# Half as many forward-transform products for the long convolution, with the even/odd recombination on VectorE

## The chip, the cores and the metric

The kernel runs on one core of one Trainium2 chip. The metric is the time of the program on the device in microseconds. TensorE does matrix products into PSUM (8 banks of 128 x 512 fp32), VectorE (DVE) and ScalarE (ACT) read PSUM and SBUF, GpSimd (POOL) reads SBUF alone, and the DMA queues bring the weights. The engines run side by side and meet at semaphores.

## The reference, cut to what matters

The whole program is two transformer blocks over 512 tokens. The change lies in the second block, in the long convolution of its Hyena part (512 channels, L = 512 tokens):

```python
def _long_conv(u, spec, bias):
    length = u.shape[1]
    uf = u.astype(jnp.float32)
    y = jnp.fft.irfft(jnp.fft.rfft(uf, n=2 * length, axis=1) * spec, n=2 * length, axis=1)[:, :length]
    return (y + uf * bias.astype(jnp.float32)).astype(u.dtype)

def _hyena_gate_conv(u, spec, bias):
    x0, x1, v = jnp.split(u, 3, axis=-1)
    return x0 * _long_conv(x1 * v, spec, bias)
```

Beside it stand a gated linear attention (four heads, `_gla_bidir`, `_gla_output`), whose output is joined with the convolution's before `w_out`, and an MLP after that.

## The kernel before

**Products.** Every fp32 product is made of three: each operand is split into a high part in fp32r (H) and the rest (L), and TensorE adds H x H, H x L and L x H in one PSUM bank. A weight slab is loaded by a DMA of SP's queue into one of three slots, ScalarE writes its high part (`high`, L696), GpSimd the low part (L655), and TensorE then runs the *unit* of the slab: 3 x kt matmuls of 128 x 512, kt being 8 for most stages and 4 for the forward transform. The order of all units is fixed, and each engine's program is written out by hand in that order.

**The forward transform, stage `uu`.** The signal (x1 v, tile `wk`) is transposed to tokens on the partitions (`turn_w`, L1921, one PSUM bank for each 128 tokens), split into `wtH` and `wtL`, and multiplied by a table `k_dft` of cosines and sines: eight units (`uu` 0 to 3 the cosines, 4 to 7 the sines) of four token tiles, 12 matmuls each. The frequencies 0 to 255 are units 0, 1 (4, 5), and those of 2, 3 (6, 7) are the mirrored ones, 512 less or more.

**The products with the filter's spectrum.** `product(k)` on VectorE (L2769) makes the complex product of unit pair k, 4 multiplications and 2 additions of 128 x 512, and for k of 2 and 3 `fold` (L2793) adds and subtracts it with that of k - 2, in place in PSUM. `high_Y` (ACT, L1118) writes the high part YH, `low_Y` (DVE) the rest YL, and semaphore `y_l` counts the YL tiles. The inverse transform (`inverse`, L1955, two slabs) begins when four of the eight are there (pair 0), and goes on to its second half with the fifth to the eighth.

**Order.** All this is woven with the last projections of the Hyena branch (`hyp`, 12 units; units 2 and 3 are gates that only the end of the convolution needs) and with the attention's steps. `WEAVE` gives the order of units: ten `hyp`, then `uu` 0, `uu` 4, `hyp` 2, `uu` 2, `uu` 6, `hyp` 3, `uu` 1, 5, 3, 7. After each `hyp` unit ACT writes the middle tap of the short convolution (`conv_middle`, L1108) and DVE adds the two others (`conv`, L2697, L2698), which frees the bank. `HEAD_STEP`, `TURN_STEP` and the like say at which step of the list an attention step or a transpose is put on each engine; `turn_head` (PE) and `gate_head` (DVE, L2757) finish one attention head each. `own.step` issues an operation of DVE and waits for it to finish, `own.mark` only issues it.

Of the kernel before, what the change touches and what calls it, by code (L numbers as in the profile page):

```python
# [22 lines left out]
ALU = mybir.AluOpType  # L23
# [103 lines left out]
def build(nc, t, out):  # L127
    ctx = ExitStack()
    with ctx:
# [157 lines left out]
        yb = [z(f"yb{i}", 54 + 2 * i, [P, S]) for i in range(2)]  # L287
# [35 lines left out]
        def pairs(even, odd):  # L323
# [36 lines left out]
            Stage("uu", 8, 4, columns(t["k_dft"], kt=4), (5, 6, 3, 4, 2, 7, 0, 1)),  # L360
# [24 lines left out]
        outs, in_bank, made = 0, {}, collections.Counter()  # L385
        parts = [Stage("sa", HT, 2, None), Stage("sb", HT, 2, None, (1, 2, 0))]
        for un in U_:
            if not un.stage.gives(un.i):
                continue
            made_here = [un]  # L390
            if un.stage.name == "sp":
                made_here = [Unit(parts[un.i], i, un.u) for i in range(HT)]
            for one in made_here:
                at[one.stage.name, one.i] = one
                one.out, one.bank = outs, one.stage.ring[made[one.stage.name] % len(one.stage.ring)]
                made[one.stage.name] += 1
# [145 lines left out]
        FILL = [(at[name, i], p) for name, i in WEAVE for p in ((0, 1) if name == "hyp" else (None,))]  # L542
# [3 lines left out]
        PAIR_STEP = [1 + FILL.index((at["uu", HT + k], None)) for k in range(HT)]  # L546
# [22 lines left out]
        CONSTS_IN = 2  # L569
# [111 lines left out]
        def _(act):  # L681
# [538 lines left out]
        def _(pe):  # L1220
# [528 lines left out]
            def spectrum(name, i):  # L1749

                c, un, k = "ab".index(name[1]), at[name, i], 0
                pe.wait_ge(high_done, un.u + 1)
                if un.free:
                    pe.wait_ge(bank_free, un.free)
                for w, a in ((WH, abH), (WH, abL), (WL, abH)):
                    if w is WL:
                        pe.wait_ge(low_done, un.u + 1)
                    for q in range(2):
                        ins = pe.matmul(bank(un.bank), w[un.slot][:, 2 * i + q, :], a[:, c, 2 * (i // 2) + q, :],
                                        start=(k == 0), stop=(k == 5))  # L1760
                        k += 1
                ins.then_inc(spec_done if i < HT - 1 else unit_done, 1)
# [158 lines left out]
            def turn_w(tt):  # L1921
# [6 lines left out]
                for i in range(HT):  # L1928
                    ins = pe.transpose(ps[:, 5 + tt % 2, i * P:(i + 1) * P], wk[:, i, tt * P:(tt + 1) * P], ident[:])
                ins.then_inc(wt_mm, 1)  # L1930

            for s_, (un, part) in enumerate(FILL):
# [13 lines left out]
                if part is None:  # L1946
                    pe.wait_ge(wt_l, HT)
                    if un.bank in (2, 3):
                        pe.wait_ge(gh_scaled, G_HEADS)
                    if un.bank == 7:  # L1950
                        pe.wait_ge(gh_y, G_HEADS)
                    unit(un, wtH, wtL)
# [107 lines left out]
        def _(dve):  # L2060
# [708 lines left out]
            def product(k):  # L2769

                re_un, im_un = at["uu", k], at["uu", HT + k]
                re, im = (tmp[2], tmp[3]) if k >= 2 else (tmp[0], tmp[1])
                ur, us, kr, ks = bank(re_un.bank), bank(im_un.bank), spec[:, COS_AT[k], :], spec[:, SIN_AT[k], :]
                dve.wait_ge(unit_done, re_un.u + 1)
                if k == 0:

                    dve.wait_ge(o_mm, G_HEADS)
                    dve.wait_ge(const_in, CONSTS_IN + 2 * len(UNFOLD))
                own.step(dve.tensor_tensor(re[:], ur, kr, ALU.mult))
                own.mark(dve.tensor_tensor(ur, ur, ks, ALU.mult))  # L2780
                dve.wait_ge(unit_done, im_un.u + 1)
                own.step(dve.tensor_tensor(im[:], us, kr, ALU.mult))
                own.step(dve.tensor_tensor(us, us, ks, ALU.mult))
                dve.tensor_tensor(us if k >= 2 else re[:], re[:], us, ALU.subtract).then_inc(bank_free, 1)
                if k >= 2:
                    taken(re_un)
                    fold(k - 2, 0)
                dve.tensor_tensor(ur if k >= 2 else im[:], ur, im[:], ALU.add).then_inc(bank_free, 1)
                taken(im_un)
                if k >= 2:  # L2790
                    fold(k - 2, 1)

            def fold(k, c):  # L2793

                b, b2 = (bank(n) for n in folded(k)[c])
                own.step(dve.tensor_tensor(b, tmp[c][:], b2, ALU.subtract if c else ALU.add))
                if (k, c) == (PAIRS - 1, 1):
                    for n in range(2):
                        low_Y(k, n)
                dve.tensor_tensor(b2, tmp[c][:], b2, ALU.add if c else ALU.subtract).then_inc(y_t, 1)  # L2800
                dve.wait_ge(y_t, PAIRS * k + c + 1)

            for s_ in range(len(FILL) + 1):
# [3 lines left out]
                if s_ in HEAD_STEP:  # L2807
                    gate_head(HEAD_STEP.index(s_))
                if un and un.stage.name == "hyp":
# [116 lines left out]
def tables():  # L2926
# [16 lines left out]
    dft = np.concatenate([cos_m, sin_m], axis=1)  # L2943
    in_halves = np.concatenate([tt[256 * j + e:256 * (j + 1):2] for e in range(2) for j in range(2)])
    spectrum = np.zeros((2, P, 8, P))
    for c, m in enumerate((cos_m, sin_m)):
        for i in range(4):
            for q in range(2):
                some = in_halves[(2 * (i // 2) + q) * P:(2 * (i // 2) + q + 1) * P]
                spectrum[c, :, 2 * i + q, :] = m[some, i % 2 * P:(i % 2 + 1) * P]  # L2950
# [15 lines left out]
    return {"k_square": f(square), "k_tri": f(tri), "k_rope": f(rope_m), "k_dft": f(dft), "k_inv": f(inverse),  # L2966
# [36 lines left out]
```

## Time and profile before

| what | value |
| --- | --- |
| time, median of 3 runs | 1576.07 us (1575.6 to 1576.08) |
| the profiled execution: its own time | 1575.74 us |
| its span (first to last instruction) | 1573.4 us |
| mean granted TensorE clock | 0.998 |
| TensorE busy | 1554.0 us, 99% of the span |
| VectorE / ScalarE / GpSimd busy | 57% / 39% / 43% |

The profile has one page (busy time, the chain that ended last, the costliest groups) and answers questions of the trace: a timeline of each engine, who waited for whom, the chain in order of time, busy time and granted clock by window. A line such as L1260 is a line of the kernel; where a helper issues for many callers, all of them have its line, and the tiles (`wtH`, `YH`) tell them apart. The start of an operation and its duration are both needed here: on TensorE the matmuls overlap, so that the distance of two starts is the price of one.

### The profile page before, as it was taken

Reading aid. Unit: us, or ns where it says so; the run is one execution under the profiler, and the core shown is the slowest. Engines: PE = TensorE matmul, PEld = TensorE weight load, DVE = VectorE, ACT = ScalarE, POOL = GpSimd, SP = SyncE. Lnnn points to the kernel's source line nnn. Section 1 sums busy time; section 2 is a strip of 40 time slices with the busy share of each in tenths; the row PEclk is TensorE's granted clock in tenths of the full one; section 3 lists DMA queues with packets and bytes.
Section 4 is the critical chain, followed back from the end, with each engine's and each line's share of the span. In section 5 each row is a group of like instructions: output and inputs, shape, how many; then the busy total and the mean of one; then the engine's idle time right before and its main releaser. Section 6 shows DMA issues by size and latency. Waiting matters only on the chain.

```text
span 1573.4 us, 19721 instructions
## 1 busy us (share of the span) xinstructions
PE 1554.0 (99%) x7744; PEld 1255.6 (80%) x7744; DVE 891.3 (57%) x1356; ACT 610.8 (39%) x985; POOL 671.4 (43%) x311
## 2 busy tenths in 40 slices
PE   8999999999999999999999999999999999999998
PEld 6877767788987888888877788888888888888887
DVE  3447685675234568775345825577687772534425
ACT  5624443674444543222222443743333322222223
POOL 3533323354841455555543343244334544444441
PEclk9999999999999999999999999999999999999999
DMA  5532121243641468773333324221243333333331
GB/s 170 173 94 68 54 67 55 81 122 97 182 122 54 135 209 263 242 250 94 97 118 91 91 84 149 67 79 49 63 146 107 94 94 95 103 98 94 94 100 61
DMA packets 268368, 177.23 MB, mean 113 GB/s; under 512 B 8242, under 2 KB 246452, under 8 KB 268021
## 3 DMA queue, kind: packets, MB, share of 16 engines
q1 hardware_dynamic: 254860, 147.20, 31.5%
q10 hardware_dynamic: 12856, 26.66, 4.9%
q0 software_dynamic: 560, 2.12, 0.4%
q8 instruction: 62, 1.02, 0.3%
q14 instruction: 30, 0.24, 0.0%
HBM read 171.70 MB, written 4.25 MB: 112 GB/s over the span
## 4 chain that ended last, share of the span: by engine, by line
PE 94%; DVE 2%; ACT 2%; issue 1%; DMA 0%; SPq 0%; ACTq 0%; DVEq 0%
PE ps L1260 53%; PE ps L1272 12%; PE ps L1286 6%; PE ps L1715 5%; PE ps L1421 3%; PE ps L1435 2%; PE ps L1426 2%; PE ps L1491 1%; PE ps L1477 1%; PE ps L1602 1%; PE ps L1355 1%; PE ps L1582 1%; PE ps L1514 1%; PE ps L1463 1%; PE ps L1500 1%
## 5 line engine op out<-in xcount | busy, mean ns | idle before, releaser
L655 POOL TENSOR_TENSOR WL<-raw,WH 128x1024 fp32r<-128x1024 f32 (+2 forms) x272 | 629.7, 2317 | 875.0 <-ACT WH L696 874.9
L696 ACT ACTIVATE WH<-raw 128x1024 fp32r<-128x1024 f32 (+2 forms) x272 | 276.0, 1015 | 710.7 <-PE ps L1260 485.9
L1260 PE MATMUL ps<-hH,WH 128*128 128x512 f32 x688 | 171.2, 391 | 0.0
L1260 PE MATMUL ps<-hL,WH 128*128 128x512 f32 x688 | 169.9, 389 | 0.0
L1260 PE MATMUL ps<-hH,WL 128*128 128x512 f32 x688 | 169.9, 389 | 0.0
L1260 PEld LDWEIGHTS ps<-hH,WH 128*128 128x128 f32 x688 | 128.4, 188 | 30.3 <-issue 3.9
L1260 PEld LDWEIGHTS ps<-hL,WH 128*128 128x128 f32 x688 | 129.2, 188 | 26.8
L1260 PEld LDWEIGHTS ps<-hH,WL 128*128 128x128 f32 x688 | 129.2, 188 | 26.8
L1272 PE MATMUL ps<-hH,WH 128*128 128x512 f32 x288 | 119.0, 413 | 0.1
L1272 PE MATMUL ps<-hH,WL 128*128 128x512 f32 x288 | 113.0, 392 | 0.0
L1272 PE MATMUL ps<-hL,WH 128*128 128x512 f32 x288 | 112.5, 391 | 0.0
L2306 DVE SCALAR_TENSOR_TENSOR x<-ps,mod,x 128x512 f32<-128x512 f32 x39 | 29.3, 751 | 119.8 <-PE ps L1260 111.1
L2083 DVE TENSOR_TENSOR mL<-tmp,mH 128x512 fp32r<-128x512 f32 x32 | 78.1, 2439 | 7.5 <-ACT mH L1198 7.5
L1272 PEld LDWEIGHTS ps<-hH,WH 128*128 128x128 f32 x288 | 54.1, 188 | 22.3 <-issue 12.3
L1272 PEld LDWEIGHTS ps<-hH,WL 128*128 128x128 f32 x288 | 54.0, 188 | 12.2
L2431 DVE SCALAR_TENSOR_TENSOR ps<-ada_w,cS,ps 128x512 f32<-128x512 f32 x80 | 60.3, 754 | 3.7 <-ACT rc L724 1.4
L1272 PEld LDWEIGHTS ps<-hL,WH 128*128 128x128 f32 x288 | 54.3, 188 | 9.6
L1260 PE MATMUL ps<-mH,WH 128*128 128x512 f32 x216 | 53.9, 392 | 0.0
L1260 PE MATMUL ps<-mL,WH 128*128 128x512 f32 x216 | 53.4, 389 | 0.0
L1260 PE MATMUL ps<-mH,WL 128*128 128x512 f32 x216 | 53.4, 389 | 0.0
L2304 DVE TENSOR_TENSOR x<-ps,x 128x512 f32<-128x512 f32 x32 | 22.1, 689 | 54.4 <-PE ps L1260 28.3
L1260 PEld LDWEIGHTS ps<-mL,WH 128*128 128x128 f32 x216 | 40.6, 188 | 8.5
(587 smaller groups left out, 2786.1 us busy)
## 6 DMA issues: line engine op xcount, KB each, us to landing
raw<-in_w_in_dram SPq DMA_DIRECT2D x64, 512.0 KB, 3.7
raw<-in_w_mlp_dram SPq DMA_DIRECT2D x64, 512.0 KB, 3.9
raw<-in_w_gate_up_dram SPq DMA_DIRECT2D x44, 512.0 KB, 3.9
ada_w<-in_w_ada_dram ACTq DMA_DIRECT2D x40, 512.0 KB, 4.8
raw<-in_w_out_dram SPq DMA_DIRECT2D x16, 512.0 KB, 4.1
raw<-in_w_ckv_dram SPq DMA_DIRECT2D x16, 512.0 KB, 3.9
raw<-in_w_down_dram SPq DMA_DIRECT2D x16, 448.0 KB, 3.8
raw<-in_w_cq_dram SPq DMA_DIRECT2D x8, 512.0 KB, 4.4
```

The source lines that it names most:

```text
L655: pool.tensor_tensor(WL[un.slot][:, 0:s_.kt, 0:n], raw[un.slot][:, 0:s_.kt, 0:n], WH[un.slot][:, 0:s_.kt, 0:n].bitcast(F32), ALU.subtract) ...
L696: act.activation(WH[un.slot][:, 0:s_.kt, 0:n], raw[un.slot][:, 0:s_.kt, 0:n], ACT.Copy).then_inc(high_done, 1)
L1260: ins = pe.matmul(dst, w[un.slot][:, q, 0:m], a[:, q, :], start=(k == 0), stop=(k == 3 * kt - 1))
L1272: ins = pe.matmul(bank(un.bank), w[un.slot][:, q, :], a[:, q, :], start=(q == 0 and e == 0), stop=(q == DT - 1 and e == 2))
L1286: ins = pe.matmul(bank(un.bank), w[un.slot][:, q, :], a[:, q, :], start=(c == 0 and e == 0), stop=(c == kt - 1 and e == 2))
L1421: pe.matmul(bank(b), high_low[e][:, 2 * c + k, tt * P:(tt + 1) * P], wh[:, k, :], start=(c == 0 and e == 0 and k == 0), stop=False)
L1426: ins = pe.matmul(bank(b), high_low[0][:, 2 * c + k, tt * P:(tt + 1) * P], wl[:, k, :], start=False, stop=False)
L1435: ins = pe.matmul(bank(b), high_low[e][:, 2 * c + k, tt * P:(tt + 1) * P], w[:, k, :], start=False, stop=(w is wl and k == 1))
L1715: ins = pe.matmul(bank(into.bank), w[un.slot][:, q, :], a[:, k0 + q, :], start=(not last and e == 0 and q == 0), stop=(last and e == 2 and ...
L2083: return dve.tensor_tensor(dl, src, dh.bitcast(F32), ALU.subtract)
L2306: dve.scalar_tensor_tensor(xm, bank(un.bank), scale(un.i), xm, ALU.mult, ALU.add).then_inc(bank_free, 1)
L2431: own.step(dve.scalar_tensor_tensor(sums, w, by, sums, ALU.mult, ALU.add))
```

## The change

The forward transform by even and odd tokens. For a frequency and its mirrored one, the cosine sums over the even tokens are equal and those over the odd tokens have opposite signs (for the sines the other way round). So the sums over the 256 even and the 256 odd tokens are made once, for 256 frequencies, and the 512 are their sums and differences. The eight units `uu` of 12 matmuls become four, `us`, of 12: each makes the even half in one bank and the odd half in another, from a slab that holds half a plane of the table `k_spec` (already there for the filter's transform). `k_dft` falls away. `turn_w` picks every second token. ScalarE copies three of each four results to SBUF (`keep_spectra`) and takes over the scaling of `wk` by the bias. VectorE makes the sums, the differences, all 16 multiplications and the rest in `first_products` and `second_products`. `WEAVE` runs all four `us` units ahead of `hyp` 2 and 3; the step of the last head moves by one on TensorE and into `first_products` on VectorE; `conv` of `hyp` 3 moves into `second_products`. The first half of the inverse transform takes its slabs' high parts first.

```diff
-WEAVE = ([("hyp", i) for i in HYP_FIRST] + [("uu", 0), ("uu", 4), ("hyp", 2), ("uu", 2), ("uu", 6), ("hyp", 3)]
-         + [("uu", i) for i in (1, 5, 3, 7)])
+WEAVE = [("hyp", i) for i in HYP_FIRST] + [("us", i) for i in range(4)] + [("hyp", i) for i in HYP_LAST]
+UU_BANK = {0: 5, 4: 6, 2: 3, 6: 4, 1: 2, 5: 0, 3: 7, 7: 1}
...
-            Stage("uu", 8, 4, columns(t["k_dft"], kt=4), (5, 6, 3, 4, 2, 7, 0, 1)),
+            Stage("us", 4, 4, lambda i: t["k_spec"][1 - i % 2][:, 4 * (i // 2):4 * (i // 2) + 4, :], gives=lambda i: False),
...
-        O_STEP, HEAD_STEP, TURN_STEP = (14, 19), (16, 17, 21, 23), (17, 17, 18, 18)
+        O_STEP, HEAD_STEP, TURN_STEP = (14, 19), (16, 17, 21, 22), (17, 17, 18, 18)
+        US_COPIED = (HT + 3, HT + 6)
...
+            def keep_spectra(un):
+
+                p, sines = un.i // 2, un.i % 2 == 0
+                first = 4 * sines + p
+                act.wait_ge(spec_done, 2 * (HT - 1) + un.i + 1)
+                act.activation(us[p][1 if sines else 0][:], bank(UU_BANK[first]), ACT.Copy).then_inc(wt_h, 1)
+                if sines:
+                    act.wait_ge(unit_done, un.u + 1)
+                    act.activation(us[p][2][:], bank(UU_BANK[first + 2]), ACT.Copy).then_inc(wt_h, 1)
...
+                if un and un.stage.name == "us":
+                    keep_spectra(un)
                 if un:
                     high(un.u + SLOTS)
...
+                if un is at["us", 3]:
+                    for c in range(HT):
+                        act.activation(wk[:, c, :], wk[:, c, :], ACT.Identity, scale=vcol("hyena_bias_2", c))
+                if un is at["hyp", 2]:
+                    high_Y(0)
                 if un is at["hyp", 3]:
-                    high_Y(0)
-                if un is at["uu", 1]:
                     act.wait_ge(gh_y, G_HEADS)
...
-                    ins = pe.transpose(ps[:, 5 + tt % 2, i * P:(i + 1) * P], wk[:, i, tt * P:(tt + 1) * P], ident[:])
+                    ins = pe.transpose(ps[:, 5 + tt % 2, i * P:(i + 1) * P], wk[:, i, MEM * (tt % 2) + tt // 2:MEM * (tt % 2 + 1):2], ident[:])
...
+            def half_spectra(un):
+
+                pe.wait_ge(high_done, un.u + 1)
+                pe.wait_ge(wt_l, HT)
+                pe.wait_ge(bank_free, un.free)
+                for e in range(2):
+                    b, k = UU_BANK[4 * (un.i % 2 == 0) + un.i // 2 + 2 * e], 0
+                    if b in (2, 3):
+                        pe.wait_ge(gh_scaled, G_HEADS)
+                    if b == 7:
+                        pe.wait_ge(gh_y, G_HEADS)
+                    for w, a in ((WH, wtH), (WH, wtL), (WL, wtH)):
+                        if w is WL:
+                            pe.wait_ge(low_done, un.u + 1)
+                        for q in (2 * e, 2 * e + 1):
+                            ins = pe.matmul(bank(b), w[un.slot][:, q, :], a[:, q, :], start=(k == 0), stop=(k == 5))
+                            k += 1
+                    ins.then_inc(unit_done if e else spec_done, 1)
...
-                begin(at["inv", e])
-                inverse(e, 0, 0)
-                inverse(e, 2, 1)
+                un = at["inv", e]
+                pe.wait_ge(high_done, un.u + 1)
+                pe.wait_ge(bank_free, un.free)
+                for n, (w, a) in enumerate(((WH, YH), (WH, YL), (WL, YH))):
+                    if w is WL:
+                        pe.wait_ge(low_done, un.u + 1)
+                    for q in (0, 2):
+                        for j, b in enumerate((5 + e, 3 + e)):
+                            pe.matmul(bank(b), w[un.slot][:, 4 * j + q, :], a[:, 4 * e + q, :],
+                                      start=(n == 0 and q == 0), stop=False)
...
+            def sums(p):
+
+                c0, c2 = bank(UU_BANK[p]), bank(UU_BANK[p + 2])
+                dve.wait_ge(wt_h, US_COPIED[p])
+                dve.wait_ge(unit_done, at["us", 2 * p + 1].u + 1)
+                own.mark(dve.tensor_tensor(c0, us[p][0][:], c2, ALU.add))
+                own.step(dve.tensor_tensor(c2, us[p][0][:], c2, ALU.subtract))
...
+            def sine_sum(p):
+
+                own.step(dve.tensor_tensor(us[p][3][:], us[p][1][:], us[p][2][:], ALU.add))
+                own.mark(times(us[p][4][:], us[p][3][:], p, SIN_AT))
+                own.step(times(us[p][3][:], us[p][3][:], p, COS_AT))
+
+            def sine_difference():
+
+                own.step(dve.tensor_tensor(us[1][2][:], us[1][2][:], us[1][1][:], ALU.subtract))
+                own.mark(times(us[1][1][:], us[1][2][:], 3, SIN_AT))
+                own.step(times(us[1][2][:], us[1][2][:], 3, COS_AT))
+
+            def folds(p):
+
+                c0, c2, s0, s2 = (bank(UU_BANK[k]) for k in (p, p + 2, 4 + p, 6 + p))
+                dve.wait_ge(bank_free, at["uu", 4 + p].out + 1)
+                dve.tensor_tensor(s0, tmp[0][:], s2, ALU.add).then_inc(bank_free, 1)
+                dve.tensor_tensor(s2, tmp[0][:], s2, ALU.subtract).then_inc(y_t, 1)
+                dve.tensor_tensor(c0, tmp[1][:], c2, ALU.subtract).then_inc(bank_free, 1)
+                if p == PAIRS - 1:
                     for n in range(2):
-                        low_Y(k, n)
+                        low_Y(p, n)
+                dve.tensor_tensor(c2, tmp[1][:], c2, ALU.add).then_inc(y_t, 1)
...
+            def first_products():
...
+                dve.wait_ge(wt_h, US_COPIED[0] - 1)
+                sine_sum(0)
+                sums(0)
+                own.mark(times(s0, c0, 0, COS_AT))
+                own.mark(times(c0, c0, 0, SIN_AT))
+                own.step(dve.tensor_tensor(s2, s2, us[0][1][:], ALU.subtract))
+                gate_head(3)
+                own.mark(times(tmp[3][:], c2, 2, COS_AT))
+                own.mark(times(c2, c2, 2, SIN_AT))
+                own.mark(times(tmp[2][:], s2, 2, COS_AT))
+                own.step(times(s2, s2, 2, SIN_AT))
+                own.mark(dve.tensor_tensor(tmp[0][:], s0, us[0][4][:], ALU.subtract))
+                own.step(dve.tensor_tensor(tmp[1][:], c0, us[0][3][:], ALU.add))
+                dve.tensor_tensor(s2, tmp[3][:], s2, ALU.subtract).then_inc(bank_free, 1)
+                dve.tensor_tensor(c2, c2, tmp[2][:], ALU.add).then_inc(bank_free, 1)
+                folds(0)
+
+            def second_products():
...
+                dve.wait_ge(wt_h, US_COPIED[1] - 1)
+                sine_sum(1)
+                sine_difference()
+                sums(1)
+                own.mark(times(s2, c0, 1, COS_AT))
+                own.step(times(c0, c0, 1, SIN_AT))
+                own.mark(dve.tensor_tensor(tmp[0][:], s2, us[1][4][:], ALU.subtract))
+                own.step(dve.tensor_tensor(tmp[1][:], c0, us[1][3][:], ALU.add))
+                own.mark(times(s2, c2, 3, COS_AT))
+                own.step(times(c2, c2, 3, SIN_AT))
+                conv(at["hyp", 3])
+                dve.tensor_tensor(s2, s2, us[1][1][:], ALU.subtract).then_inc(bank_free, 1)
+                dve.tensor_tensor(c2, c2, us[1][2][:], ALU.add).then_inc(bank_free, 1)
+                folds(1)
...
-                if un and un.stage.name == "hyp":
+                if un and un.stage.name == "hyp" and un is not at["hyp", 3]:
                     conv(un)
...
-                if un is at["hyp", 3]:
+                if un is at["us", 1]:
+                    first_products()
+                if un is at["hyp", 2]:
                     for n in range(2 * PAIRS):
                         low_Y(0, n)
-                if s_ in PAIR_STEP:
-                    product(PAIR_STEP.index(s_))
-                if s_ == PAIR_STEP[0]:
-                    for c in range(HT):
-                        own.mark(dve.tensor_scalar(wk[:, c, :], wk[:, c, :], vcol("hyena_bias_2", c), None, ALU.mult))
+                    second_products()
```

## Rows read from the trace of the kernel before

**Rows 1.** The page: busy time of each engine, share of the span, instructions.
```profile
PE 1554.0 (99%) x7744; PEld 1255.6 (80%) x7744; DVE 891.3 (57%) x1356; ACT 610.8 (39%) x985; POOL 671.4 (43%) x311
```
**Rows 2.** The chain that ended last, in time order (start, length, piece), 1137 to 1160 us.
```profile
1137.21 10.89 PE ps L1260 x48
...
1148.13 0.70 DVE tmp L2782
...
1153.23 0.70 DVE YL L2083
...
1153.98 5.73 PE ps L1960 x24
```
**Rows 3.** Timeline of TensorE: start, length, what, count, idle time before it.
```profile
1114.32 1.07 PE L1260 MATMUL ps<-wtH,WH 128*128 128x512 f32 x4
...
1117.40 1.18 PE L1260 MATMUL ps<-wtH,WH 128*128 128x512 f32 x4
...
1120.25 0.39 PE L1272 MATMUL ps<-hH,WH 128*128 128x512 f32 x1
...
1131.61 0.39 PE L1272 MATMUL ps<-hH,WH 128*128 128x512 f32 x1
...
1137.05 1.07 PE L1260 MATMUL ps<-wtH,WH 128*128 128x512 f32 x4
...
1147.93 0.39 PE L1960 MATMUL ps<-YH,WH 128*128 128x512 f32 x1
...
1153.98 0.50 PE L1960 MATMUL ps<-YH,WH 128*128 128x512 f32 x1 [0.45 <-DVE YL L2083]
```
**Rows 4.** Timeline of VectorE: start, length, what, idle time before it.
```profile
1120.45 0.69 DVE L2782 TENSOR_TENSOR tmp<-ps,spec 128x512 f32<-128x512 f32 x1 [0.60 <-PE ps L1260]
...
1128.18 0.74 DVE L2697 SCALAR_TENSOR_TENSOR x0c<-ps,vec,x0c 128x504 f32<-128x504 f32 x1 [2.61 <-ACT x0c L1108]
...
1129.62 0.68 DVE L2779 TENSOR_TENSOR tmp<-ps,spec 128x512 f32<-128x512 f32 x1
...
1140.14 2.48 DVE L2083 TENSOR_TENSOR YL<-ps,YH 128x512 fp32r<-128x512 f32 x4
...
1145.31 0.69 DVE L2784 TENSOR_TENSOR tmp<-tmp,ps 128x512 f32<-128x512 f32 x1
1145.91 0.68 DVE L2788 TENSOR_TENSOR tmp<-ps,tmp 128x512 f32<-128x512 f32 x1
1146.63 0.69 DVE L2779 TENSOR_TENSOR tmp<-ps,spec 128x512 f32<-128x512 f32 x1
...
1164.20 0.69 DVE L2855 TENSOR_TENSOR tmp<-tmp,x0c 128x512 f32<-128x512 f32 x1
```
**Rows 5.** Timeline of ScalarE, the same columns.
```profile
1126.43 1.06 ACT L696 ACTIVATE WH<-raw 128x1024 fp32r<-128x1024 f32 x1 [5.28 <-PE ps L1272]
1127.39 0.76 ACT L1108 ACTIVATE x0c<-ps,vec 128x512 f32<-128x512 f32 x1
...
1138.51 2.04 ACT L1122 ACTIVATE YH<-ps 128x512 fp32r<-128x512 f32 x4
```
**Rows 6.** Windows of 1 us: busy time by engine, then PEclk, DMA share, GB/s.
```profile
927.00:928.00 1.00, 1.00 (x4) 0.71 (x4) 0.00 (x0) 0.00 (x0) 0.34 (x1) 0.50 0.09 16
...
930.00:931.00 1.00, 1.00 (x7) 0.79 (x6) 0.00 (x0) 0.00 (x0) 0.00 (x0) 1.00 0.61 183
```
**Rows 7.** Timeline of TensorE, around that clock dip and at the program's start.
```profile
923.85 1.95 PE L1239 MATMUL ps<-ones,acc 128*128 128x1 f32 x16
...
925.65 2.92 PE L1715 MATMUL ps<-fH,WH 128*128 128x512 f32 x7
...
930.54 1.75 PE L1715 MATMUL ps<-fH,WL 128*128 128x512 f32 x7
...
8.32 2.06 PE L1355 MATMUL ps<-hH,WH 128*128 128x512 f32 x4 [0.95 <-ACT WH L696]
...
11.55 1.17 PE L1355 MATMUL ps<-hL,WH 128*128 128x512 f32 x4
```

More of the change, by code:

```diff
@@ L286, in build @@
         wtL = z("wtL", 68, [P, HT, S], F32R)
-        yb = [z(f"yb{i}", 54 + 2 * i, [P, S]) for i in range(2)]
+        us = [[z(f"us{p}{i}", kb, [P, S]) for i, kb in enumerate(places)]
+              for p, places in enumerate(((34, 36, 38, 40, 42), (44, 54, 56, 66, 98)))]
         YH = z("YH", 0, [P, 2 * HT, S], F32R)
@@ L385, in build, with spectra @@
         outs, in_bank, made = 0, {}, collections.Counter()
+        halves = Stage("uu", 8, 2, None)
+        def spectra(p, cos_u, sin_u):
+            nonlocal outs
+            for k, u in ((p, cos_u), (4 + p, sin_u), (p + 2, cos_u), (6 + p, sin_u)):
+                one = at["uu", k] = Unit(halves, k, u)
+                one.out, one.bank = outs, UU_BANK[k]
+                outs += 1
+                in_bank[one.bank] = outs
         parts = [Stage("sa", HT, 2, None), Stage("sb", HT, 2, None, (1, 2, 0))]
         for un in U_:
+            if un.stage.name == "us":
+                base = 4 * (un.i % 2 == 0) + un.i // 2
+                un.free = max(in_bank.get(UU_BANK[k], 0) for k in (base, base + 2))
+                if un.i == 1:
+                    spectra(0, un.u, un.u - 1)
             if not un.stage.gives(un.i):
@@ L399, in build @@
                 in_bank[one.bank] = outs
+            if un is at["hyp", 3]:
+                spectra(1, at["us", 3].u, at["us", 2].u)
         SUMS_AT = 22
@@ L540, in cross_ended @@
             return [un for un, some in (cross_some(s_) if s_ >= 0 else []) if some[-1] == DT - 1]
-        FILL = [(at[name, i], p) for name, i in WEAVE for p in ((0, 1) if name == "hyp" else (None,))]
+        CONSTS_IN = 2
+        FILL = [(at[name, i], p) for name, i in WEAVE for p in ((0, 1) if name == "hyp" and i not in HYP_LAST else (None,))]
         KEND_STEP, STATE_STEP, FB_STEP = (2, 3, 4, 5), (6, 8, 10, 11), (12, 15)
-        O_STEP, HEAD_STEP, TURN_STEP = (14, 19), (16, 17, 21, 23), (17, 17, 18, 18)
+        O_STEP, HEAD_STEP, TURN_STEP = (14, 19), (16, 17, 21, 22), (17, 17, 18, 18)
         O_BANK = (2, 5, 2, 3)
-        PAIR_STEP = [1 + FILL.index((at["uu", HT + k], None)) for k in range(HT)]
+        US_COPIED = (HT + 3, HT + 6)
+        US_MADE = CONSTS_IN + 2 * len(UNFOLD)
         def ended_at(s_):
@@ L1758, in spectrum @@
                     for q in range(2):
-                        ins = pe.matmul(bank(un.bank), w[un.slot][:, 2 * i + q, :], a[:, c, 2 * (i // 2) + q, :],
+                        ins = pe.matmul(bank(un.bank), w[un.slot][:, 4 * (i % 2) + 2 * (i // 2) + q, :], a[:, c, 2 * (i // 2) + q, :],
                                         start=(k == 0), stop=(k == 5))
@@ L1945, in _ @@
                         turn_w(tt)
[L1946 to L1952, printed above, removed]
+                if un.stage.name == "us":
+                    half_spectra(un)
+                elif part is None:
+                    pe.wait_ge(wt_h, US_COPIED[1] - 1)
+                    unit(un, hH, hL)
                 else:
@@ L2767, in low_Y @@
                 rest(bank(b), YH[:, q, :], YL[:, q, :]).then_inc(y_l, 1)
[L2769 to L2797, printed above, removed]
-                    for n in range(2):
-                        low_Y(k, n)
-                dve.tensor_tensor(b2, tmp[c][:], b2, ALU.add if c else ALU.subtract).then_inc(y_t, 1)
-                dve.wait_ge(y_t, PAIRS * k + c + 1)
+            def sums(p):
[4 more added lines that the diff above has]
+                own.step(dve.tensor_tensor(c2, us[p][0][:], c2, ALU.subtract))
@@ new lines, in times @@
+            def times(dst, src, k, table):
+                return dve.tensor_tensor(dst, src, spec[:, table[k], :], ALU.mult)
+            def sine_sum(p):
[6 more added lines that the diff above has]
+                own.step(times(us[1][2][:], us[1][2][:], 3, COS_AT))
@@ new lines, in folds @@
+            def folds(p):
[5 more added lines that the diff above has]
+                if p == PAIRS - 1:
+                    for n in range(2):
+                        low_Y(p, n)
+                dve.tensor_tensor(c2, tmp[1][:], c2, ALU.add).then_inc(y_t, 1)
+                dve.wait_ge(bank_free, at["uu", 6 + p].out + 1)
+                dve.wait_ge(y_t, PAIRS * p + 2)
@@ new lines, in first_products @@
+            def first_products():
+                c0, c2, s0, s2 = (bank(UU_BANK[k]) for k in (0, 2, 4, 6))
+                dve.wait_ge(const_in, US_MADE)
+                dve.wait_ge(wt_h, US_COPIED[0] - 1)
[14 more added lines that the diff above has]
+                folds(0)
@@ new lines, in second_products @@
+            def second_products():
+                c0, c2, s0, s2 = (bank(UU_BANK[k]) for k in (1, 3, 5, 7))
+                dve.wait_ge(wt_h, US_COPIED[1] - 1)
[12 more added lines that the diff above has]
+                folds(1)
@@ L2949, in tables @@
                 some = in_halves[(2 * (i // 2) + q) * P:(2 * (i // 2) + q + 1) * P]
-                spectrum[c, :, 2 * i + q, :] = m[some, i % 2 * P:(i % 2 + 1) * P]
+                spectrum[c, :, 4 * (i % 2) + 2 * (i // 2) + q, :] = m[some, i % 2 * P:(i % 2 + 1) * P]
     inverse = np.zeros((2, P, 8, P))
@@ L2965, in tables @@
     f = lambda a: np.ascontiguousarray(a, dtype=np.float32)
-    return {"k_square": f(square), "k_tri": f(tri), "k_rope": f(rope_m), "k_dft": f(dft), "k_inv": f(inverse),
+    return {"k_square": f(square), "k_tri": f(tri), "k_rope": f(rope_m), "k_inv": f(inverse),
             "k_spec": f(spectrum), "k_z": f(z_m[:, in_halves]), "k_decay": f(decay_m[in_halves]), "k_reset": f(reset_m)}
```

6 lines of the change are left out of this document (2 added, 4 removed).

## The prediction

> **What bounds the kernel now.** First the page: TensorE is busy for 1554.0 of 1573.4 us [rows 1], so anything taken off TensorE counts, as long as nobody else is then late. Second the chain that ended last, near the change: it runs through TensorE up to 1148.1 us, leaves it for VectorE from there to 1153.94, and comes back at 1153.98 [rows 2]. So the last products of the convolution are already VectorE's: TensorE waits for them only 0.45 us, between the two halves of the inverse transform [rows 3], but VectorE has no slack. Third the timelines: TensorE does `uu` 0 from 1114.32, reaches the last four `uu` units at 1137.05 and the inverse transform at 1147.93 [rows 3]. VectorE's stretch from 1120.45 to 1153.9 is what the change rewrites. Its 57% over the whole span [rows 1] says nothing about that stretch.
>
> **TensorE: what is removed.** A unit of 12 matmuls takes 2.72 us: two of them and the 24 matmuls of a `hyp` unit fill 1120.25 to 1131.61, 11.36 us with a head's transposes of 0.35 us and some hundredths to restart, which is 0.227 us for each of 48 matmuls [rows 3]. Eight `uu` units become four `us`: 48 matmuls less, 48 x 0.227 = **10.9 us**. Laid out: `us` 0 from 1114.32, `us` 1 from 1117.40 to 1120.25 as `uu` 4 was, transposes to 1120.60, `us` 2 to 1123.45, `us` 3 to 1126.17, `hyp` 2 to 1131.61, `hyp` 3 to 1137.05. TensorE is ready for the inverse at 1137.05 instead of 1147.93 [rows 3].
>
> **ScalarE.** Six copies of 0.6 us replace nothing, and four scalings of `wk` come over from VectorE. They lie in time that was idle (5.28 us before 1126.43 alone) [rows 5], and no slab is late: the next ones are cast after each unit as before, GpSimd has four low parts less, and SP's queue four loads less. On the path is only what stands between the end of `hyp` 2 at 1131.61 and VectorE: 0.26 until ScalarE sees it (the unit that now ends at 1131.61 less 5.44 has its cast at 1126.43), the cast of the inverse's slab (next start 0.97 later), `conv_middle` 0.76 [rows 5], so its `conv` starts at **1133.65**. `high_Y(0)`, 2.04 us for four [rows 5], runs beside `conv` and a step ahead of `low_Y`.
>
> **VectorE: the sum.** Three start-to-start prices: 0.60 us for a 128 x 512 TENSOR_TENSOR whose successor doesn't wait (1145.31 to 1145.91), 0.72 where it waits for the result (1145.91 to 1146.63), 1.44 for a `conv` (1128.18 to 1129.62); four `low_Y` take 2.48 [rows 4]. Operands all in SBUF cost the same 0.69 us as PSUM ones [rows 4], so the copies make nothing faster.
> First products: the sums need `us` 1, whose end is that of `uu` 4, so they start at 1120.45, where L2782 starts now [rows 4]. From there 17 TENSOR_TENSORs (12 at 0.60, 5 at 0.72) and `gate_head` (0.66) are 11.6 us: done at 1132.1. VectorE then idles 1.5 us for `conv` of `hyp` 2 at 1133.65.
> Second products, all in one queue: `conv` 1.44, four `low_Y` 2.41 (to 1137.5), `sine_sum`, `sine_difference`, `sums` and four multiplications with two additions, 14 operations, 8 of them waited for: 9.4 (1146.9), `conv` of `hyp` 3 1.44 (moved here; its ScalarE part is done by 1139.1, and its bank has no taker before), two differences 1.33 (1149.7), two folds 1.2 and 0.1 until the second is written (1151.0), ScalarE's copy 0.6, `low_Y` 0.68 beginning 1151.67. The fifth YL tile is there at 1152.35 and TensorE goes on at **1152.42**, against 1153.98 [rows 2]: 1.56 us earlier. The seventh comes at 1154.9, before TensorE wants it (1155.3). Against now VectorE does 40 TENSOR_TENSORs for 32, which eats what the removed waits give. Everything behind (yL, the copies of y, the transposes, `wo`) hangs on the inverse as now, 5.6 us after its restart [rows 2].
>
> **Where the 10.9 us go.** TensorE starts the inverse at 1137.65 (four `low_Y`, 0.6 us late), has 24 matmuls that it may do, 5.6 us, and stands from about 1143.2 to 1152.4: **9 us idle**. 10.9 - 0.6 - 9.2 + 0.45 (the wait there now) = 1.56, the same figure.
>
> **What an idle TensorE costs.** The trace shows it twice. After 16 matmuls of one column and half a microsecond of nothing (923.3 to 925.6), the granted clock is at 0.50, 1.2 instead of 2.4 GHz, for about 3.4 us with TensorE fully busy, and back at 1.00 by 930 [rows 6]; 14 matmuls took 4.89 us (925.65 to 930.54) [rows 7] where 14 x 0.227 + 0.13 is 3.3, a loss of 1.6 us. At the program's start four matmuls take 2.06 us at 8.3 and 1.17 at 11.55 [rows 7]; with the transposes there some 2.4 us are lost. After 9 us of nothing I expect the half clock as certain as these rows can make it; how long it stays is bounded by 1.6 and 2.4 us of loss, nearer to neither, so 2.0. Below zero it can't be, above it could double if the clock came back late. All matmuls after the restart are on the path, so the loss counts in full.
> The Trainium skill speaks against this change in the same way (TensorE: Matmul & The Clock Gate, HAM oscillation): it says that gaps in TensorE's work throw it back to the half clock, and that the time after each such gap is paid at half speed. By that rule the 1.56 us turn into a loss; without it they would stand, at 1574.5 us.
>
> **The small edits.** `turn_w` reads every second column of `wk`; no matmul in the rows reads with a step. Bounds: nothing, or the 16 transposes (2.1 us) twice as long, +2.1; I take nothing, since their 512-byte blocks are the smallest work TensorE has here. The Trainium skill (SBUF — State Buffer, Door 1) says that steps of fp32 within a 16-byte line are read at full rate, which a step of two elements is; no run shows it yet. The slabs are half a table plane, 256 KB as before, four fewer: hidden. `gate_head(3)` now ends at 1124.5, and `us` 3 needs bank 7 at 1124.8: 0.3 us of cover; if it's gone, TensorE and with it `conv` of `hyp` 2 come later by what is missing.
>
> **Sum.** -1.56 + 2.0 = +0.4 us. The profiled execution would go from 1575.74 to 1576.2; it lies 0.3 below the median, so the forecast is **1576.5 us**.
>
> **Rivals.**
> 1. The stall doesn't cost the clock, or costs it where TensorE waits anyway: 1576.07 - 1.56 = 1574.5. Against it: both places in [rows 6, 7], shorter than this one. It is still within 0.2%. Chance 0.12.
> 2. TensorE stays the bound, the 10.9 us come out nearly whole: 1565 to 1568. VectorE would have to finish 9 us earlier; 34 operations and more in one queue at measured prices stand against it. With a partial form (VectorE's chain 2 us or more shorter than I count, 1572 or less): chance 0.13.
> 3. Slower: the clock comes back late. The rows that price it follow 2 us of near idleness and a start with sparse work; this stall is 9 us, and behind it TensorE may run at 1.2 GHz through the second half of the inverse and much of the `wo` units that follow. Its price is half the time at the lower clock; it decides from 4.7 us, which is 9.4 us at half clock, against 3.4 in [rows 6]. At twice the upper row, 4.8, it gives 1576.07 - 1.56 + 4.8 = 1579.3. On the same side lie the transposes at double price (+2.1) and a chain in which every operation costs 0.72 (some 15 of those after 1133.65 are counted at 0.60: +1.8); with both, 1580.4. Chance of the lot 0.17.
>
> **Chances and range.** My forecast 0.58, rival 1 0.12, rival 2 0.13, rival 3 0.17. About 0.2% (3.15 us) is what a measurement of this kernel can tell from no change: 1572.9 to 1579.2. Faster 0.13, same 0.70, slower 0.17. The range runs from rival 1 with some tenths (1574.0) to a doubled clock price, 1576.07 - 1.56 + 4.8 = 1579.3, or both transposes and clock at their upper ends (1579.0): 1574.0 to 1579.3.
>
> **What would show it.** In the profile of the changed kernel: TensorE reaches the inverse's first matmul about 10.3 us sooner after the first `us` unit than now (23.3 against 33.6 us after it); a wait of about 9 us of the inverse's matmuls for YL on VectorE, one of the longest of the kernel; PEclk at 0.50 for 3 to 5 us after it; VectorE almost without idle time in the 20 us before; the span within 2 us of 1573.4. Wrong are the steps if the wait is under 6 us (then the VectorE sum is too long), if PEclk stays at 1.00 (rival 1), or if the transposes of `wk` take over 1.3 us for 8.

## The result and the profile after

The changed kernel takes **1579.58 us** (median of 10 runs, 1578.49 to 1581.59) beside 1576.05 us (10 runs, 1575.6 to 1576.5) for the one before, on one chip: ratio 1.0024, 95% interval 1.0015 to 1.0032. It is slower by 3.5 us, where 1576.5 was forecast and "within 0.2%" was held likeliest; it lies 0.3 us above the range.

The profiled execution is the slowest of the ten (1581.59 us, span 1579.6, mean granted clock 0.992), 6.2 us of span over [rows 1]'s execution. The page, busy time and the chain that ended last by engine:

```profile
PE 1547.9 (98%) x7696; PEld 1250.2 (79%) x7696; DVE 896.7 (57%) x1360; ACT 614.4 (39%) x991; POOL 667.1 (42%) x307
...
PE 93%; DVE 4%; ACT 2%; issue 1%; DMA 0%; SPq 0%; ACTq 0%; DVEq 0%
```

TensorE has the 48 matmuls less. It is busy only 6 us less, since some of the rest run slower. TensorE's waits (line waited, for whom, us in total, times, longest):

```profile
PE ps L2012 <- DVE YL L2142: 11.2, 1, 11.2
PE ps L1404 <- DMA tok<-in_x_dram: 5.0, 1, 5.0
PE ps L1390 <- ACT WH L716: 2.1, 1, 2.1
...
PE ps L2027 <- DVE YL L2142: 0.5, 1, 0.5
PE ps L1982 <- DVE og L2816: 0.5, 1, 0.5
```

The first line is the stall that was foretold, 11.2 us instead of 9. Its place on TensorE's timeline (start, length, what, count, idle before), which answers to [rows 3]:

```profile
1101.29 1.20 PE L1964 MATMUL ps<-ident,wk 128*128 128x128 f32 x8 [0.17 <-DVE wk L2761]
1105.10 1.11 PE L1964 MATMUL ps<-ident,wk 128*128 128x128 f32 x8
...
1115.47 0.61 PE L1982 MATMUL ps<-wtH,WH 128*128 128x512 f32 x2
...
1139.58 1.21 PE L2027 MATMUL ps<-YH,WH 128*128 128x512 f32 x4 [0.48 <-DVE YL L2142]
...
1156.54 0.80 PE L2012 MATMUL ps<-YH,WH 128*128 128x512 f32 x1 [11.18 <-DVE YL L2142]
1157.13 0.63 PE L2012 MATMUL ps<-YL,WH 128*128 128x512 f32 x1
1157.55 0.63 PE L2012 MATMUL ps<-YH,WL 128*128 128x512 f32 x1
...
1162.25 0.53 PE L2012 MATMUL ps<-YL,WH 128*128 128x512 f32 x1
1162.61 0.40 PE L2012 MATMUL ps<-YH,WL 128*128 128x512 f32 x1
...
1164.92 0.39 PE L1321 MATMUL ps<-yH,WH 128*128 128x512 f32 x1
```

Read it by distances of starts. From the first `us` matmul to the inverse's first are 24.1 us (23.3 foretold, 33.6 before): 9.5 of TensorE's 10.9 us are there, the rest goes to two short waits. From the same matmul to the restart (the first matmul after the stall) are 41.07 us; before it was 39.66 [rows 3]. The chain lost **1.4 us** where it should have gained 1.56. Then the 24 matmuls of the second half take 1164.92 - 1156.54 = 8.38 us, against the 5.6 us that followed the restart before, from 1153.98 [rows 3] to this row of TensorE's timeline of before: **2.8 us** more.

```profile
1159.55 0.39 PE L1286 MATMUL ps<-yH,WH 128*128 128x512 f32 x1
```

After the first, the 24 start 0.42 to 0.43 us apart up to 1162.25, and 0.23 apart after 1162.61. The windows of 2 us (busy PE, PEld, DVE, ACT, POOL, then PEclk, DMA share, GB/s) show the same, and that the clock had fallen within the stall:

```profile
1148.00:1150.00 2.00, 0.00 (x0) 0.00 (x0) 1.93 (x4) 0.00 (x0) 0.00 (x0) 0.72 0.00 0
1150.00:1152.00 2.00, 0.00 (x0) 0.00 (x0) 1.93 (x4) 0.00 (x0) 0.00 (x0) 0.50 0.00 0
...
1160.00:1162.00 2.00, 2.00 (x6) 1.54 (x6) 2.00 (x4) 0.00 (x0) 0.00 (x0) 0.50 0.04 8
1162.00:1164.00 2.00, 2.00 (x9) 1.61 (x8) 0.52 (x2) 0.20 (x1) 0.00 (x0) 0.87 0.00 0
...
1214.00:1216.00 2.00, 2.00 (x11) 2.00 (x11) 0.22 (x2) 0.20 (x1) 0.57 (x1) 0.50 0.08 24
```

PEclk 0.50 is 1.2 of 2.4 GHz. So of the 6.2 us: 1.4 chain, 2.8 clock, and 1.15 by which `us` began later (1115.47 against 1114.32). That part goes back to a wait for the first slab at the program's start, 2.1 us here and 0.9 before; the seven variants below, with the same code there, reach `us` at 1114.2 to 1115.1 after a first wait of 0.9 to 1.2 us, so most of it belongs to this execution; 0.2 us are the strided transposes. The last window shows another 0.50, beside the statistics of the next stage; that stretch (1210.83 to 1219.75; before, 1205.46 to 1213.61) took the remaining 0.8 us longer, and the profile of before has no dip there.

Why the chain is late stands in VectorE's timeline, which answers to [rows 4]:

```profile
1120.21 2.27 DVE L2838 TENSOR_TENSOR us<-us,spec 128x512 f32<-128x512 f32 x2
...
1133.42 0.69 DVE L2862 TENSOR_TENSOR ps<-tmp,ps 128x512 f32<-128x512 f32 x1
1135.61 0.74 DVE L2756 SCALAR_TENSOR_TENSOR x0c<-ps,vec,x0c 128x504 f32<-128x504 f32 x1 [1.50 <-ACT x0c L1128]
...
1139.44 0.68 DVE L2842 TENSOR_TENSOR us<-us,us 128x512 f32<-128x512 f32 x1
1140.15 3.52 DVE L2838 TENSOR_TENSOR us<-us,spec 128x512 f32<-128x512 f32 x2
1143.70 0.69 DVE L2848 TENSOR_TENSOR us<-us,us 128x512 f32<-128x512 f32 x1
1144.43 1.29 DVE L2838 TENSOR_TENSOR us<-us,spec 128x512 f32<-128x512 f32 x2
```

The same two multiplications take 3.52 us at 1140.15 and 1.29 us at 1144.43. Line L2838 by its forms (duration in ns, least, median, most; first and last start):

```profile
L2838 DVE TENSOR_TENSOR ps<-ps,spec x8: 689/691/700, 1123.8 to 1150.4; 128x512 f32<-128x512 f32 x8
L2838 DVE TENSOR_TENSOR us<-us,spec x6: 680/692/2906, 1120.2 to 1145.0; 128x512 f32<-128x512 f32 x6
```

GpSimd's timeline:

```profile
1119.59 1.74 POOL L675 TENSOR_TENSOR WL<-raw,WH 128x512 fp32r<-128x512 f32 x1 [1.86 <-ACT WH L716]
1122.80 2.40 POOL L675 TENSOR_TENSOR WL<-raw,WH 128x1024 fp32r<-128x1024 f32 x1 [1.47 <-ACT WH L716]
...
1134.89 2.40 POOL L675 TENSOR_TENSOR WL<-raw,WH 128x1024 fp32r<-128x1024 f32 x1 [3.02 <-ACT WH L716]
1140.33 2.79 POOL L675 TENSOR_TENSOR WL<-raw,WH 128x1024 fp32r<-128x1024 f32 x1 [3.04 <-ACT WH L716]
```

Multiplications with an operand in PSUM never take more than 0.70 us, those from 1123.85 on beside GpSimd's row of 1122.80 included. One with both in SBUF took 2.91, while GpSimd wrote a slab's low part from 1140.33 to 1143.12, itself 0.39 us longer than alone. Read so, the first of the pair, done at about 1140.8, held GpSimd, and the second waited for GpSimd's end. The small collision at 1120.21 (2.27 for 1.3, GpSimd 1.74) costs 0.8 us more: TensorE's wait of 0.5 us for `gate_head` follows from it, and `conv` of `hyp` 2 comes at 1135.61, where 1133.65 was foretold: 1.15 by the late start, and 0.8.

### The profile page after: what moved, and what is told of

Read it like the earlier page. It is cut to its first block, busy times and chain, and to the rows that moved or that the text cites. A ratio compares the mean times of both kernels' runs of the same rounds, so it can differ in the third digit from the quotient of the medians.

```text
span 1579.6 us, 19619 instructions
## 1 busy us (share of the span) xinstructions
PE 1547.9 (98%) x7696; PEld 1250.2 (79%) x7696; DVE 896.7 (57%) x1360; ACT 614.4 (39%) x991; POOL 667.1 (42%) x307
## 4 chain that ended last, share of the span: by engine, by line
PE 93%; DVE 4%; ACT 2%; issue 1%; DMA 0%; SPq 0%; ACTq 0%; DVEq 0%
PE ps L1295 52%; PE ps L1307 12%; PE ps L1321 6%; PE ps L1750 5%; PE ps L1456 3%; PE ps L1470 2%; PE ps L1461 2%; PE ps L1526 1%; PE ps L1512 1%; PE ps L1637 1%; PE ps L1390 1%; PE ps L1617 1%; PE ps L1549 1%; PE ps L1498 1%; PE ps L1535 1%
## 5 line engine op out<-in xcount | busy, mean ns | idle before, releaser
L1307 PEld LDWEIGHTS ps<-hH,WL 128*128 128x128 f32 x272 | 51.0, 188 | 11.6
```

What stands on the lines that cost most here:

```text
L1307: ins = pe.matmul(bank(un.bank), w[un.slot][:, q, :], a[:, q, :], start=(q == 0 and e == 0), stop=(q == DT - 1 and e == 2))
```

## The experiments

Theory A: the collisions of SBUF-only operations with GpSimd cost 3.0 us (2.2 and 0.8), the clock 2.4 to 2.8; without both, the forecast's sum stands. Rivals: the chain is longer in all its operations; the clock costs nothing and something behind the restart is late; the 10.9 us of TensorE were never there. TensorE restarts and half-rate stretches of all kernels stand in one table at the end of this section. E1 to E4 share 25 runs of the kernel before (1575.95 us), E5 to E7 27 of them (1575.81); the two groups ran on different chips, and neither has runs of the changed kernel beside them, so a difference to its 1579.58 is less firm than a ratio.

**E1: keep GpSimd away from the second pair.** The slab that GpSimd splits at 1140.33 isn't needed before `wo`; its high part, and with it the low one, now waits for the end of `sine_difference`.

```diff
 # ScalarE
-                    high(un.u + SLOTS)
+                    if un is not at["hyp", 3]:
+                        high(un.u + SLOTS)
+                    act.wait_ge(unit_done, un.u + 1)
...
+            act.wait_ge(w_ok, HT + 1)
+            high(at["hyp", 3].u + SLOTS)
             high_Y(1)
 # VectorE, sine_difference
-                own.step(times(us[1][2][:], us[1][2][:], 3, COS_AT))
+                times(us[1][2][:], us[1][2][:], 3, COS_AT).then_inc(w_ok, 1)
+                own.settle()
+                dve.wait_ge(w_ok, HT + 1)
```

> The changed kernel, with one cast moved: ScalarE casts the slab of the first output-projection unit only once VectorE has finished the last of its six operations on two SBUF tiles ahead of the second sums; so GpSimd's low part of that slab no longer runs beside them. Theory A (an operation of VectorE with both inputs in SBUF stands while GpSimd runs): the two multiplications that take 3.52 us in the changed kernel take 1.3, TensorE goes on 2.2 us sooner after its stall, the time falls from 1579.6 to about 1577.4. Rival B (these multiplications are slow of themselves, or the chain is long for another reason): they stay at 3.5 us and the time at 1579.6.

Measured: 1577.35 us (1576.39 to 1578.04, 10 runs), ratio 1.0007 (0.9998 to 1.0017), 2.2 us under the changed kernel. VectorE's timeline of E1:

```profile
1139.62 1.30 DVE L2842 TENSOR_TENSOR us<-us,spec 128x512 f32<-128x512 f32 x2
```

Same operations, same tiles, 1.30 instead of 3.52 us. What moved is the slab's cast, ScalarE's part and with it GpSimd's, which now starts at 1144.14. ScalarE is no rival: here it copies from SBUF to SBUF beside the pair (`yH`, 1139.28 to 1141.46), and the pair isn't slower for it. A holds for the larger collision, and the time is the 1577.4 expected.

**E2: keep TensorE busy in the stall.** 45 matmuls with zero weights add nothing to bank 5; they wait only for the zeros, written long before, and stand between the halves of the inverse.

```diff
+            pe.wait_ge(gh_r, 3)
+            for _ in range(45):
+                pe.matmul(bank(5), zeros[:], YH[:, 0, :], start=False, stop=False)
             for n, (e, q, c) in enumerate(((0, 1, 2)
```

> The changed kernel, with 45 matmuls of a zero weight tile (they add zero to a bank in use) between the two halves of the inverse transform, 10.2 us of work in a stall of 11.2. Theory A (the stall costs the clock): the granted clock stays at 1.00 through the stall, the 24 matmuls behind it take 5.6 us and not 8.4, and the dip some 50 us later may go as well; the time falls by 2.8 to 3.6 us to 1576.0 to 1576.8. Rival B (the half clock is hidden by VectorE behind the stall): the clock stays up but the time stays at 1579.6.

Measured: 1577.18 us (1576.51 to 1578.9), ratio 1.001 (1.0001 to 1.002), 2.4 under the changed kernel and 0.4 above the upper end expected. TensorE's timeline of E2:

```profile
1155.53 0.50 PE L2015 MATMUL ps<-YH,WH 128*128 128x512 f32 x1 [1.01 <-DVE YL L2148]
```

The restart matmul takes 0.50 us as in [rows 3], the half-rate stretch is gone (5.63 us for the 24), and the collision is still there (3.51 us). So TensorE's standing still is what lowers the clock. The prices add up: E2 is 1.2 above before (the chain), the changed kernel 2.4 above E2 (the clock). Six of E2's runs took 1576.5 to 1577.2 us at clock 0.998 or 0.999, the four others 1578.3 to 1578.9 at 0.997; what takes the clock in those is not in the profiled one.

**E3: the second pair's products on 64 of 512 columns.**

```diff
+                W = slice(0, 64)
...
-                own.step(dve.tensor_tensor(us[p][3][:], us[p][1][:], us[p][2][:], ALU.add))
+                own.step(dve.tensor_tensor(u[3][:, W], u[1][:, W], u[2][:, W], ALU.add))
```

(and so for all 14 operations; the arithmetic of this pair leaves out 448 of its 512 columns)

> The changed kernel, with the 14 sums and multiplications of the second pair narrowed from 512 to 64 columns (448 of 512 channels of that pair are left out of the arithmetic). Theory A (VectorE's one queue ahead of the fifth low tile holds TensorE back): 14 x 0.47 us and the 2.2 us beside GpSimd go, TensorE goes on 8.8 us sooner, the stall shrinks to 2 or 3 us and the clock holds, and the time is about 1568, which shows the 10.9 us that the transform saves. Rival B (something other than VectorE's queue holds the inverse back): 1575 or more.

Measured: 1572.69 us (one run), 4.7 us above the 1568 expected. TensorE goes on 6.5 us sooner instead of 8.8, and the clock, expected to hold, falls and costs 1.4; the last microsecond of the 4.7 is open. The timelines of VectorE and of GpSimd in E3 tell where the 8.8 was wrong:

```profile
1140.08 2.48 DVE L2897 TENSOR_TENSOR us<-us,spec 128x64 f32<-128x64 f32 x1
...
1140.06 2.41 POOL L675 TENSOR_TENSOR WL<-raw,WH 128x1024 fp32r<-128x1024 f32 x1 [3.03 <-ACT WH L716]
```

An eighth of the columns, and still 2.48 us: the price is the wait for GpSimd, not the width, while the other narrow ones take some 0.2 us. The expectation had let that wait vanish. A stall of 4.71 us remained, with half-rate matmuls behind it (6.94 us for the 24). Without the stall 1572.7 - 4.7, and 1.4 for the clock, would be 1566.6, an estimate from this one run: the forecast's rival 2 (1565 to 1568), the 10.9 us of TensorE. VectorE's queue holds them back.

**E4: sums and differences of the sines ahead of `conv` of `hyp` 2.** VectorE was idle for 1.5 us there. They read `us` tiles that are long ready; the inverse's second slab waits for them with its cast, as in E1.

```diff
+                if un is at["hyp", 2]:
+                    dve.wait_ge(wt_h, US_COPIED[1] - 1)
+                    sine_sum(1)
+                    sine_difference()
                 if un and un.stage.name == "hyp" and un is not at["hyp", 3]:
                     conv(un)
...
-                sine_sum(1)
-                sine_difference()
                 sums(1)
```

> The changed kernel, with the six operations on SBUF tiles of the second pair moved ahead of the short convolution of gating unit 2, into VectorE's 1.5 us of idle time, and the cast of the second inverse slab behind them, so that GpSimd is idle beside them. Theory A: 1.5 us of idle time and 3.0 us of waiting for GpSimd go, TensorE starts the inverse some 2.6 us later and goes on 4.5 us sooner, with a stall of about 5 us; the time is 1575.1 if the clock falls as it does now, 1572 to 1573 if the stall is short enough to keep it. Rival B (no waiting for GpSimd): only the 1.5 us go, 1578.

Measured: 1575.64 us (1573.07 to 1576.85), ratio 0.9996 (0.9986 to 1.0005), 0.5 above the 1575.1 expected. TensorE goes on 3.6 us sooner, not 4.5: the small collision, counted as gone, is still there (2.27 us for the first pair). TensorE now has two stalls of 3.2 us, and after each the clock is down (PEclk 0.54 from 1142 to 1144 and from 1154 to 1156); its timeline:

```profile
1141.89 1.86 PE L2031 MATMUL ps<-YH,WH 128*128 128x512 f32 x4 [3.21 <-DVE YL L2146]
...
1152.51 0.80 PE L2016 MATMUL ps<-YH,WH 128*128 128x512 f32 x1 [3.28 <-DVE YL L2146]
```

The first stall costs TensorE 1.6 us in the 24 matmuls behind it and the second 1.5, but only the second's are paid: the inverse's first half runs into the second stall anyway, and E5, with both stalls filled, goes on the same 37.48 us after the first `us` matmul. So the clock costs 1.5 us here (7.12 against 5.6), as the 1.48 us between E4 and E5 say too. Two of the ten runs, at clock 0.996 and 0.997, took 1573.1 and 1573.3.

**E7: the forecast's chain, with neither of the two prices.** E1, the small collision removed too (the cast of `us` 3's slab waits for ScalarE's copy after `us` 1), and 36 zero-weight matmuls.

```diff
+                if un is at["us", 1]:
+                    high(at["us", 0].u + SLOTS)
```

> Run e1 (the cast of the first output-projection slab behind the SBUF operations) with two more edits: the cast of the slab of us 3 comes behind ScalarE's copy of us 1, so that GpSimd is idle beside the first three SBUF operations as well; and 36 matmuls of a zero weight tile keep TensorE busy in the stall. It takes out both prices that the runs showed, the waiting for GpSimd and the clock. Theory A (the chain of the prediction was right but for these two): TensorE goes on 1.4 to 1.6 us sooner than in the kernel before, the clock stays at 1.00, the time is 1574.2 to 1574.6. Rival B (another part of the chain was undercounted): 1576 or more.

Measured: 1574.07 us (1573.54 to 1574.85), ratio 0.999 (0.998 to 0.9999), 0.1 under the span expected. Two rows decide. E7's VectorE timeline:

```profile
1133.65 0.74 DVE L2768 SCALAR_TENSOR_TENSOR x0c<-ps,vec,x0c 128x504 f32<-128x504 f32 x1 [1.60 <-ACT x0c L1129]
```

And its TensorE timeline:

```profile
1152.40 0.50 PE L2021 MATMUL ps<-YH,WH 128*128 128x512 f32 x1 [0.89 <-DVE YL L2154]
```

The forecast had 1133.65 and 1152.42. Its chain is thereby borne out as a sum, but for the two collisions.

**E5 and E6: E4 with TensorE kept busy.** E5 puts 13 zero-weight matmuls into `hyp` 3's unit and 19 between the halves; E6 takes 11 and 19 and removes the small collision too.

> Run e4 (the SBUF operations of the second pair first) with zero-weight matmuls in both of its stalls, 13 within the unit of gating tile 3 and 19 between the halves of the inverse. Theory A (even stalls of 3.2 us cost the clock, which falls behind them in e4): the clock stays at 1.00 and the time falls from 1575.6 to about 1574.0. Rival B (the dips in e4 lie where TensorE waits anyway): 1575.6 as in e4.

> Run e5 with the cast of the slab of us 3 behind ScalarE's copy of us 1, so that VectorE's first three SBUF operations don't wait for GpSimd either: 0.9 us less in VectorE's chain, 1573.1, and faster than the kernel before by 0.15 to 0.2%. Rival B (the 0.9 us are taken up by VectorE's wait for the short convolution): 1574.0 as in e5.

Measured: E5 1574.16 us (1572.37 to 1574.98), ratio 0.9988 (0.9979 to 0.9998). E6 **1573.03 us** (1571.72 to 1573.48, 11 runs), ratio 0.9982 (0.9973 to 0.999): 2.8 us under the kernel before, 6.6 under the changed one. What is left in E6's profile is a dip of the clock at another place:

```profile
1206.00:1208.00 2.00, 2.00 (x11) 1.96 (x11) 0.55 (x2) 0.20 (x1) 0.30 (x1) 0.50 0.17 43
1208.00:1210.00 2.00, 2.00 (x13) 1.92 (x13) 1.87 (x4) 1.38 (x2) 0.00 (x0) 0.70 0.76 224
```

Two of E6's runs took 1571.7 us at clock 0.999, the others about 1573 at 0.997 or 0.998. This dip alone doesn't make the difference of 1.3 us: the stretch around it took 8.6 us (1202.56 to 1211.17) against 8.15 in before, which has none there.

All kernels, from their TensorE timelines, in us:

| kernel | time | first `us` to restart | stall(s) | 24 matmuls after |
| --- | --- | --- | --- | --- |
| before | 1576.0 | 39.66 | 0.45 | 5.6 |
| changed | 1579.58 | 41.07 | 11.2 | 8.38 |
| E1 | 1577.35 | 38.93 | 9.1 | 8.05 |
| E2 | 1577.18 | 41.11 | filled | 5.63 |
| E3 | 1572.69 | 34.62 | 4.7 | 6.94 |
| E4 | 1575.64 | 37.48 | 3.2, 3.3 | 7.12 |
| E5 | 1574.16 | 37.48 | filled | 5.63 |
| E7 | 1574.07 | 38.17 | filled | 5.62 |
| E6 | 1573.03 | 36.66 | filled | 5.60 |

## Why the prediction was wrong, step by step

- **TensorE, 10.9 us less, and what bounds the stretch: right.** The inverse begins 24.1 us after the first `us` matmul; the 0.8 over 23.3 is nearly all the wait for `gate_head` (0.5, and slower matmuls around it); the wait for the fourth YL, foretold as 0.6, made 0.65.
- **VectorE's chain: right but for one sentence**, "Operands all in SBUF cost the same 0.69 us as PSUM ones". This is the step that failed. It is true while GpSimd is idle and was carried over to a stretch in which GpSimd splits slabs. It cost 2.2 us in `sine_sum` (E1) and 0.8 in `first_products`; the chain came out at +1.4 instead of -1.56. Without both it is -1.49 (E7: 38.17 against 39.66). The 11.6 us of the first products add up to 11.5 from their own terms, which changed nothing, as VectorE idles behind them.
- **The kernel before has rows that say so,** later in its span than the stretch the forecast read. Before's tile `mL` (ns, least, median, most):

```profile
L2083 DVE TENSOR_TENSOR mL<-tmp,mH x32: 693/2556/2566, 1224.5 to 1475.5; 128x512 fp32r<-128x512 f32 x32
```

  One such collision, on before's VectorE timeline:

```profile
1201.99 2.38 DVE L2329 TENSOR_TENSOR acc<-acc,tmp 128x512 f32<-128x512 f32 x1 [0.95 <-ACT tmp L742]
```

  and on its GpSimd timeline:

```profile
1201.42 2.40 POOL L655 TENSOR_TENSOR WL<-raw,WH 128x1024 fp32r<-128x1024 f32 x1 [3.04 <-ACT WH L696]
```

  The same line takes 2.48 us for four of `YL` from PSUM tiles [rows 4], and 2.56 us for one of `mL` from `tmp` and `mH`, both in SBUF. A start at 1201.99 and a length of 2.38 end at 1204.37, 0.55 after GpSimd's end at 1203.82. The Trainium skill (SBUF — State Buffer, Who interferes with whom) has this as a rule: a VectorE instruction with two SBUF inputs contends with a GpSimd instruction that reads SBUF, and the lock on what they share is exclusive. The traces agree, on both sides (VectorE 3.52 instead of 1.30, GpSimd 2.79 instead of 2.40). It was the rule that spoke against the copies to SBUF, and it was not weighed.
- **The clock: right in kind, too small.** 2.0 us was taken between 1.6 and 2.4; the profiled stall of 11.2 us lost 2.8, E1's of 9.1 lost 2.4 (8.05 against 5.6), and by the medians E2 gives 2.4. The row of a short gap (1.6) was averaged in, though its gap was half a microsecond; the upper row was the nearer one. Against E1, whose stall is the forecast's 9 us: -0.7 (38.93 against 39.66) + 2.4 = 1.7 above before, measured 1.4. The Trainium skill's rule that was weighed (TensorE: Matmul & The Clock Gate, HAM oscillation) says that gaps in TensorE's work throw it back to the half clock; the traces agree for each long stall that was left unfilled (11.2, 9.1, 4.7 and twice 3.2 us).
- **The strided transposes: right.** 1.20 and 1.11 us for 8, 0.2 us above before in sum. The Trainium skill (SBUF — State Buffer, Door 1) said so, and the trace agrees but for these 0.2 us.
- **`gate_head(3)`, 0.3 us of cover: gone,** as the text allowed, to the small collision: 0.5 us of wait.
- **The signs that the text named:** the wait (11.2 for 9) and the two transposes came as said; the span was to stay within 2 us of 1573.4 and is 6.2 over, and PEclk stayed low for 5.7 us behind the stall where 3 to 5 were said.
- **Slabs, queues and ScalarE's copies: right as far as TensorE shows.** It waits for none of them in this stretch. GpSimd's splitting was counted by its length alone, not by what it collides with.
- **Rivals.** Rival 3 named 1579.3 us, 0.3 from the median, but by a clock coming back late from 9.4 us at half rate. It came back 5.7 us after the restart. Of the 3.1 us over the forecast, by E2, 2.8 are the chain's (1.2 above before instead of 1.56 under it) and 0.4 the clock's (2.4 instead of 2.0); that the sum lies so near rival 3's number is luck. Its "dearer chain" (+1.8) named the place, with another cause and too small a price. Rival 2 is excluded by the stall, and rival 1 by the half-rate rows and E2.
- **Still open:** why the times of the changed kernel spread over 3.1 us and those of before over 0.9. Runs at clock 0.992 are the three at 1580.6 to 1581.6. The second dip, at 1214 in the profiled run, was not separated by an experiment; it stands in the profiles of the changed kernel, E5 and E6, and in none of the others. The dip at 927 [rows 6] is missing in those of E6 and E7.

## What to carry to other kernels

Before an operation's price is carried from one place to another, ask what GpSimd does there and where its two operands lie: one operand in PSUM keeps a VectorE operation out of GpSimd's way, and otherwise its price is up to the rest of GpSimd's instruction, however narrow it is. When work is taken off the busiest engine and the next is late by microseconds, subtract the slower clock after the stall from the gain, and fill the stall with matmuls that add nothing. A change that loses 0.2% can hold a gain of 0.2%: here it lay in a moved cast, a moved pair of sums and some thirty matmuls of zero weights.

## What the runs showed of the hardware

- A 128 x 64 operation with both inputs in SBUF took 2.48 us beside GpSimd, some 0.2 alone: the wait doesn't shrink with the work (E3).
- Both sides pay: GpSimd's 128 x 1024 took 2.79 us instead of 2.40, its 128 x 512 1.74 instead of 1.30.
- A stall of 3.2 us lowered the granted clock as well as one of 11.2 (E4): 1.5 us lost in the 24 matmuls behind the second (7.12 against 5.6), against 1.4, 2.4 and 2.8 behind 4.7, 9.1 and 11.2.
- 45 zero-weight matmuls in a row, with nothing else on TensorE, kept the clock at 1.00 (mean 0.998 over the span).
- The clock also fell to 0.50 beside the statistics' matmuls of one column and the filling ones of `keep_busy` between them (at 1214 in the changed kernel, at 1206 in E6), where the longest wait is 0.2 us.
